# Query tiles ahead of everything on VectorE, scores at once with alternating products, and another choice of three unsplit units in a hybrid decoder layer

## The chip, the cores and the metric

The kernel runs on the 8 NeuronCores of one Trainium2 chip (two dies of four cores). Every core runs the same program on its own 128 prompt tokens, with the 128 before them as keys, and on 8 new tokens of its own sample; no core waits for another. The metric is the device time of the slowest core in microseconds (us), median of several runs.

## What is computed

One layer of a hybrid decoder, in float32. Cut to what matters:

```python
u = rms_norm(x, g_pre) @ w_in + b_in          # 1024 -> q 512, k 128, v 128, up 512, ga 1024, gp 1024
s = q @ k.T * HEAD_DIM**-0.5 + bias           # 8 query heads of 64, 2 kv heads, window of 128, with sinks
p = exp(s - max(s, sink)); p = p / (sum(p) + exp(sink - max))
o = p @ v
z = windowed_mean(up, windows 2, 4, 8, 16) - up;  z = (z @ w_grp) * scale
m = sigmoid(ga) * (o @ w_attn_up) + sigmoid(gp) * (z @ w_pool_up)
h = x + rms_norm(m @ w_out, g_post_mix)
y = h + rms_norm(square(relu(rms_norm(h, g_pre_mlp) @ w_mlp_up)) @ w_mlp_down, g_post_mlp)
```

Outputs are y, and the last keys, values and pooling inputs as new states.

## The kernel before

**Units.** All weights come as 106 units of 128 x 1024 float32 (512 KB), in one fixed order: key, value, four query units (U_Q), four pooling units (U_UP, numbers 6 to 9), sixteen gate units (U_G, from 10), eight mixing units, eight of w_out, 32 of the MLP's first and 32 of its second product. SyncE issues their DMAs in that order into a ring of 12 slots (line 306); unit n waits until unit n - 12 has been used. The bias tile (1 MB) goes in after unit 5 and the board of small inputs after unit 6 (lines 308, 310).

**Split and direct units.** A direct unit (the set DIRECT) is multiplied as it is, in float32: 8 products, each two instructions in the trace (direct_unit, line 859). Any other unit is split first: ScalarE writes its high half as float16 (high, line 442), VectorE the remainder (low, line 577), and TensorE makes three float16 products for each of the 8 pieces, 24 in all (product, lines 850 to 852). Eight pairs of halves are kept.

**Order on each engine.** It is written out by hand. TensorE: key, value, four query units; three transposes of the values (line 921); pooling unit 0; the eight score products (line 931), once all query tiles stand in SBUF; the sample's scores (line 938); pooling units 1 to 3; gate units 0 to 5; transposes of the probabilities (line 954); gate units 6 to 9; probabilities times values (line 970); gate units 10 to 12; the pooling product (line 981); gate units 13 to 15; mixing; w_out (line 1015 for the first three); and the MLP. A unit's PSUM bank is one of three in rotation, so each waits until the unit three before it has been read.

VectorE: scaling of the query tiles (query, lines 627 to 631), with low halves of the pooling units in between; copies of the values (line 650); pooling unit 0's copy to SBUF (up_copy, lines 656, 657); scores plus bias with row maximum (line 667), for heads 0 to 3, then 4 to 7, each half followed by small steps on the statistics (lines 673 to 675); then the sample; then, for each half, the reciprocal of the row sum (lines 691, 692), a low half of a gate unit and an up_copy; then low halves of gate units.

ScalarE: high halves; the exponentials of a half (lines 477, 470) when its statistics are there; then, for each gate unit, its sigmoid (line 490) and the high half of the unit five further on.

GpSimd (POOL): from the reciprocals on, eight multiplications that normalise the probabilities (line 342), then the windowed sums of the pooling branch (lines 354 to 375). The probabilities' transposes wait for the first, the pooling product for the last.

A head is hh = 4 g + i: its kv head g names the 64 partitions ("lane") on which its product contracts (line 931) or writes (line 970).

## Time and profile before

| | us |
|---|---|
| median of 3 runs | 221.2 |
| lowest and highest | 220.57, 221.47 |
| the profiled execution: time | 221.21 |
| the profiled execution: span of its slowest core (core 4) | 219.4 |
| spans of its eight cores, 0 to 7 | 213.2, 217.3, 217.7, 211.2, 219.4, 214.8, 212.0, 217.9 |

Busy in core 4: TensorE 190.6 us (87% of the span), VectorE 163.6 (75%), ScalarE 133.9 (61%), GpSimd 71.1 (32%). The DMA moved 59.54 MB.

The profile shows one execution. Times in it are counted from the start of the span. "PEclk" is the share of full clock that TensorE was granted. In the views by line, the three numbers behind "x" and the count are the shortest, the median and the longest duration in ns, and behind them stand the first and the last start in us.

### The profile page before, as it was taken

What the parts mean: (1) busy time and instruction counts of PE and PEld (TensorE: products, weight loads), DVE (VectorE), ACT (ScalarE), POOL (GpSimd) and SP (SyncE); (2) the same over time, 40 slices, a digit from 0 to 9 for tenths busy, and PEclk for the clock granted to TensorE, in tenths of its full rate; (3) what the DMA queues carried; (4) which work ended last, traced back from release to release, by engine and by line L of the source; (5) the groups of instructions that cost most, each with busy time, mean ns of one, the idle gap of its engine ahead of it and who ended that gap; (6) DMA issues with size and microseconds to landing.
All of it is one profiled execution on the core that took longest, in us unless ns stands there. A gap on an engine that the chain in (4) does not pass through costs nothing.

```text
span 219.4 us, 6065 instructions; the slowest of 8 cores (211.2 to 219.4 us)
## 1 busy us (share of the span) xinstructions
PE 190.6 (87%) x2587; PEld 181.4 (83%) x2587; DVE 163.6 (75%) x237; ACT 133.9 (61%) x195; POOL 71.1 (32%) x67
## 2 busy tenths in 40 slices
PE   1599817999899999899869989999999899999950
PEld 1389816799799999889859988998998899999950
DVE  0569438586888779827974799999999998674734
ACT  2744143877683895325632999898897676646510
POOL 1001300079999930006704980000000312234512
PEclk9999995599999999999997999999999999999995
DMA  6999999937999999709999857999999999997002
GB/s 130 301 345 321 329 347 344 344 138 190 282 314 315 332 335 301 243 0 331 288 286 333 302 193 252 317 288 321 334 336 343 340 347 320 288 318 300 4 0 102
DMA packets 16442, 59.54 MB, mean 271 GB/s; under 512 B 1952, under 2 KB 1952, under 8 KB 16288
## 3 DMA queue, kind: packets, MB, share of 16 engines
q1 hardware_dynamic: 16416, 59.17, 82.8%
q8 instruction: 20, 0.33, 0.7%
q14 instruction: 6, 0.05, 0.1%
HBM read 58.27 MB, written 0.89 MB: 270 GB/s over the span
## 4 chain that ended last, share of the span: by engine, by line
PE 38%; DVE 23%; POOL 13%; DMA 13%; issue 5%; SPq 3%; ACT 3%; DVEq 0%; POOLq 0%; ACTq 0%
DVE w_lo L586 16%; DMA ring<-in_weights 13%; PE ps L850 10%; PE ps L852 10%; PE ps L851 10%; POOL large L342 6%; POOL win L366 3%; PE ps L931 3%; PE ps L1015 2%; SPq L306 2%; DVE large L795 2%; ACT w_hi L442 2%; POOL ext_w L360 1%; DVE w_lo L577 1%; PE ps L859 1%
## 5 line engine op out<-in xcount | busy, mean ns | idle before, releaser
L442 ACT ACTIVATE w_hi<-ring 128x1024 f16<-128x1024 f32 (+1 forms) x64 | 90.8, 1423 | 30.3 <-DMA ring<-in_weights 23.6
L850 PE MATMUL ps<-x_own,w_hi 128*128 128x136 f16 (+1 forms) x416 | 77.7, 228 | 4.5 <-DVE x_own L765 2.0
L851 PE MATMUL ps<-x_own,w_hi 128*128 128x136 f16 (+1 forms) x416 | 77.6, 227 | 0.0
L852 PE MATMUL ps<-x_own,w_lo 128*128 128x136 f16 (+1 forms) x416 | 77.6, 227 | 0.0
L586 DVE SCALAR_TENSOR_TENSOR w_lo<-ring,w_hi 128x2048 f16<-128x2048 f32 x28 | 64.7, 2326 | 7.5 <-ACT w_hi L442 7.5
L577 DVE SCALAR_TENSOR_TENSOR w_lo<-ring,w_hi 128x1024 f16<-128x1024 f32 x36 | 46.1, 1287 | 15.4 <-ACT w_hi L442 15.2
L850 PEld LDWEIGHTS ps<-x_own,w_hi 128*128 128x128 f16 x416 | 41.7, 100 | 6.6 <-issue 2.6
L850 PE MATMUL ps<-large,w_hi 128*128 128x136 f16 x256 | 45.6, 223 | 1.1 <-DVE large L797 1.1
L852 PE MATMUL ps<-large,w_lo 128*128 128x136 f16 x256 | 45.6, 223 | 0.0
L851 PE MATMUL ps<-large,w_hi 128*128 128x136 f16 x256 | 45.6, 223 | 0.0
L851 PEld LDWEIGHTS ps<-x_own,w_hi 128*128 128x128 f16 x416 | 41.6, 100 | 0.1
L852 PEld LDWEIGHTS ps<-x_own,w_lo 128*128 128x128 f16 x416 | 41.6, 100 | 0.0
L850 PEld LDWEIGHTS ps<-large,w_hi 128*128 128x128 f16 x256 | 25.0, 98 | 1.5 <-DVE large L797 1.2
L852 PEld LDWEIGHTS ps<-large,w_lo 128*128 128x128 f16 x256 | 25.0, 98 | 0.0
L851 PEld LDWEIGHTS ps<-large,w_hi 128*128 128x128 f16 x256 | 25.0, 98 | 0.0
L342 POOL TENSOR_SCALAR large<-large,stat 128x256 f32<-128x256 f32 x8 | 13.5, 1698 | 18.8 <-DVE stat L692 18.8
L408 POOL TENSOR_TENSOR total<-sq,total 128x136 f32<-128x136 f32 x6 | 10.9, 1822 | 22.0 <-ACT sq L525 22.0
L408 POOL TENSOR_TENSOR total<-sq,eps_h 128x136 f32<-128x136 f32 x1 | 1.8, 1799 | 42.7 <-ACT sq L525 42.7
L525 ACT ACTIVATE sq<-ps 128x136 f32<-128x136 f32 x16 | 4.3, 272 | 11.5 <-PE ps L1015 5.7
L931 PE MATMUL ps<-board,q_t 64*128 64x256 f32 x16 | 5.7, 651 | 5.8 <-DVE q_s L631 5.8
L859 PE MATMUL ps<-mix,ring 128*128 128x136 f32 x80 | 10.0, 282 | 0.8 <-DVE branch L753 0.8
L859 PEld LDWEIGHTS ps<-mix,ring 128*128 128x128 f32 x80 | 9.5, 190 | 1.3 <-issue 1.3
(164 smaller groups left out, 289.5 us busy)
## 6 DMA issues: line engine op xcount, KB each, us to landing
ring<-in_weights SPq DMA_DIRECT2D x106, 512.0 KB, 9.1
x<-in_x_t SPq DMA_DIRECT2D x2, 528.0 KB, 6.2
large<-in_bias SPq DMA_DIRECT2D x1, 1024.0 KB, 14.9
out_y_t<-h SPq DMA_DIRECT2D x2, 272.0 KB, 2.2
board<-in_board SPq DMA_DIRECT2D x1, 516.0 KB, 17.6
out_board<-board SPq DMA_DIRECT2D x1, 324.0 KB, 15.5
vec<-in_vectors SPq DMA_DIRECT2D x1, 36.0 KB, 1.9
```

The source lines that it names most:

```text
L306: sp.dma_start(ring[:, n % SLOTS, :], I["weights"][n]).then_inc(w_in[n % SLOTS], 16)
L342: pool.tensor_scalar(prob[:, hh, :], prob[:, hh, :], stat[:, RR, hh:hh + 1], None, ALU.mult).then_inc(normed, 1)
L366: chained(pool.tensor_tensor(dst[:, t:, lo:], src[:, t:, lo:], src[:, t:, lo - half:EW - half], ALU.add))
L408: chained(pool.tensor_tensor(total[:, :], sq[:, j, 0:R], before[:, :], ALU.add))
L442: act.activation(w_hi[:, i % PAIRS:i % PAIRS + count, :], ring[:, n % SLOTS:n % SLOTS + count, :], ACT.Copy, scale=W_SCALE).then_inc(hi_r, ...
L577: dve.scalar_tensor_tensor(out=w_lo[:, i % PAIRS, :], in0=ring[:, n % SLOTS, :], scalar=W_SCALE, in1=w_hi[:, i % PAIRS, :], op0=ALU.mult, ...
L586: dve.scalar_tensor_tensor(out=w_lo[:, i:i + 2, :], in0=ring[:, q:q + 2, :], scalar=W_SCALE, in1=w_hi[:, i:i + 2, :], op0=ALU.mult, op1=AL ...
L850: pe.matmul(out, wh, ah, start=first, stop=False)
L851: pe.matmul(out, wh, al, start=False, stop=False)
L852: return pe.matmul(out, wl, ah, start=False, stop=last)
L859: mm = pe.matmul(out, slot(n, k), rhs(k), start=k == 0, stop=k == KD - 1)
L931: mm = pe.matmul(ps[:, 4 + hh // 2, (hh % 2) * 2 * WIN:(hh % 2 + 1) * 2 * WIN], q_t[lane, i, :], k_t[lane, 0:2 * P], start=True, stop=True)
```

## The change

The set of direct units holds the first three pooling units in place of the first three gate units. VectorE scales all four query tiles one behind the other, and its low halves of gate units 0 to 2, which are new, come behind the statistics and reciprocals. TensorE makes the scores ahead of pooling unit 0, in an order that alternates between the two kv heads; the semaphore `scored` then counts in the order of SCORED_AT. The wait for `kv_r` of 3, which is the new keys' copy on the board, moves behind the scores. The products of probabilities and values alternate in the same way. On ScalarE the high half of pooling unit 3 goes behind both halves of the exponentials.

```diff
-DIRECT = {U_K, U_V, U_Q, U_G, U_G + 1, U_G + 2} | set(range(U_OUT, U_M))
+DIRECT = {U_K, U_V, U_Q, U_UP, U_UP + 1, U_UP + 2} | set(range(U_OUT, U_M))
+HEAD_ORDER = [g * GRP + i for i in range(GRP) for g in range(KVH)]
+SCORED_AT = (1, 3, 2, 4)
 # ScalarE
-            for n in range(U_UP + PT_ + AHEAD_G):
+            for n in range(U_UP + 2):
                 high(n)
             chained(act.activation(warm[:, :], eps[:, :], ACT.Exp))
-            high(U_G + AHEAD_G)
...
                 exps(GRP * half, GRP * half + GRP)
-                high(U_G + AHEAD_G + 1 + half)
+                high(U_UP + 2 + half)
...
-            for n in range(U_G + AHEAD_G + 3, U_G + LEAD):
+            for n in range(U_G, U_G + LEAD):
                 high(n)
 # VectorE
             low(U_Q + 3)
-            query(0)
+            for i in range(QT):
+                query(i)
             low(U_UP)
-            query(1)
-            low(U_UP + 1)
-            query(2)
-            low(U_UP + 2)
-            query(3)
...
-            low(U_UP + 3)
...
-            up_copy(0)
             dve.wait_ge(bias_in, 16)
...
-                    dve.wait_ge(scored, b + 1)
+                    dve.wait_ge(scored, SCORED_AT[b])
...
-                low(U_G + half)
-            up_copy(1)
+                low(U_UP + 1 + half)
+                up_copy(half)
...
+            low(U_UP + 3)
             for half in range(2):
...
-                low(U_G + 2 + half)
+                low(U_G + half)
                 up_copy(2 + half)
...
-            for n in range(U_G + 4, U_G + G_TURN + LEAD):
+            for n in range(U_G + 2, U_G + G_TURN + LEAD):
                 low(n)
 # TensorE
-            own_unit(U_UP, 0)
             pe.wait_ge(freed["D"], order[U_Q + QT - 1])
-            pe.wait_ge(kv_r, 3)
-            for hh in range(HEADS):
+            for hh in HEAD_ORDER:
...
+            own_unit(U_UP, 0)
             pe.wait_ge(v_turned, 2)
+            pe.wait_ge(kv_r, 3)
...
-            for hh in range(HEADS):
-                g, i = hh // GRP, hh % GRP
-                lane = slice(g * HD, (g + 1) * HD)
+            for i in range(GRP):
                 for c in range(2):
-                    pe.matmul(ps[lane, 4, i * P:(i + 1) * P], v_rows[:, c, lane], prob_t[:, hh, c, :], start=c == 0, stop=c == 1)
+                    for g in range(KVH):
+                        lane = slice(g * HD, (g + 1) * HD)
+                        pe.matmul(ps[lane, 4, i * P:(i + 1) * P], v_rows[:, c, lane], prob_t[:, g * GRP + i, c, :],
+                                  start=c == 0, stop=c == 1)
```

high and low return at once for a unit in DIRECT, so `low(U_UP)`, `low(U_UP + 1)` and `low(U_UP + 2)` do nothing in the new kernel.

## Rows read from the trace of the kernel before

**Rows 1.** The page, chain of work that ended last, shares by engine.
```profile
PE 38%; DVE 23%; POOL 13%; DMA 13%; issue 5%; SPq 3%; ACT 3%; DVEq 0%; POOLq 0%; ACTq 0%
```

**Rows 2.** Span and mean granted TensorE clock of a core.
```profile
core 0: 213.2 us, clock 0.975
...
core 3: 211.2 us, clock 0.992
core 4: 219.4 us, clock 0.956
```

**Rows 3.** Core 4 by stretch: start:end, length, busy by engine, PEclk, DMA share, GB/s.
```profile
28.00:34.00 6.00, 0.40 (x7) 0.20 (x4) 2.98 (x6) 3.66 (x4) 0.00 (x0) 0.91 1.00 350
34.00:40.00 6.00, 5.78 (x18) 4.37 (x20) 4.90 (x23) 1.61 (x6) 0.00 (x0) 0.50 1.01 336
...
113.50:120.70 7.20, 7.17 (x94) 7.20 (x95) 4.13 (x13) 2.13 (x7) 2.25 (x4) 0.76 1.00 342
```

**Rows 4.** Core 4, one line at a time: the path's milestones.
```profile
L921 PE MATMUL ps<-ident,v_t x3: 272/273/275, 25.3 to 25.6; 128*128 128x128 f32 x2, 128*8 128x128 f32 x1
L342 POOL TENSOR_SCALAR large<-large,stat x8: 934/1856/2131, 45.0 to 57.0; 128x256 f32<-128x256 f32 x8
L954 PE MATMUL ps<-ident,large x16: 272/273/327, 56.3 to 58.9; 128*128 128x128 f32 x16
L970 PE MATMUL ps<-large,board x32: 272/273/323, 65.1 to 68.2; 128*64 128x128 f32 x32
L981 PE MATMUL ps<-z,board x16: 174/266/377, 73.7 to 75.3; 128*128 128x128 f32 x8, 128*128 128x8 f32 x8
L1015 PE MATMUL ps<-mix,ring x48: 279/279/355, 92.0 to 97.5; 128*128 128x136 f32 x48
```

**Rows 5.** Core 0, one line at a time.
```profile
L921 PE MATMUL ps<-ident,v_t x3: 272/273/274, 26.8 to 27.0; 128*128 128x128 f32 x2, 128*8 128x128 f32 x1
L342 POOL TENSOR_SCALAR large<-large,stat x8: 932/1856/2126, 40.7 to 52.7; 128x256 f32<-128x256 f32 x8
L1015 PE MATMUL ps<-mix,ring x48: 279/279/354, 87.7 to 93.2; 128*128 128x136 f32 x48
```

**Rows 6.** Core 3, the normalising line.
```profile
L342 POOL TENSOR_SCALAR large<-large,stat x8: 922/1670/2491, 39.0 to 49.6; 128x256 f32<-128x256 f32 x8
```

**Rows 7.** Timeline of TensorE, core 4: scores; three float32 gate units.
```profile
34.22 5.66 PE L931 MATMUL ps<-board,q_t 64*128 64x256 f32 x16 [5.82 <-DVE q_s L631]
...
46.43 5.77 PE L859 MATMUL ps<-sq,ring 128*128 128x136 f32 x48
```

**Rows 8.** Timeline of TensorE, core 3: parts of the scores, two windows.
```profile
31.52 1.13 PE L931 MATMUL ps<-board,q_t 64*128 64x256 f32 x4 [3.00 <-DVE q_s L631]
...
32.71 0.92 PE L931 MATMUL ps<-board,q_t 64*128 64x256 f32 x6
```

**Rows 9.** Timeline of VectorE, core 4: last query tile, scores of heads 4 to 7, a pooling copy, a reciprocal's sum.
```profile
33.69 0.34 DVE L630 TENSOR_SCALAR q_t<-ps,scaled 128x128 f32<-128x128 f32 x1
...
39.20 0.42 DVE L667 CUSTOM_DVE_ANT_0 large<-ps,large 128x256 f32<-128x256 f32 x1
...
41.00 0.16 DVE L675 TENSOR_SCALAR stat<-stat 128x4 f32<-128x4 f32 x1
...
43.47 0.37 DVE L656 TENSOR_SCALAR ext<-ps,vec 128x143 f32<-128x143 f32 x1 [2.31 <-PE ps L852]
...
44.54 0.14 DVE L691 TENSOR_TENSOR stat<-stat 128x4 f32<-128x4 f32 x1
```

**Rows 10.** Timeline of ScalarE, core 4: first half of exponentials, from its start to the next high half.
```profile
39.38 0.21 ACT L477 ACTIVATE stat<-stat 128x4 f32<-128x4 f32 x1 [4.38 <-DVE stat L675]
...
41.46 1.04 ACT L442 ACTIVATE w_hi<-ring 128x1024 f16<-128x1024 f32 x1
```

**Rows 11.** Timeline of VectorE, core 3: low halves back to back.
```profile
46.31 6.37 DVE L577 SCALAR_TENSOR_TENSOR w_lo<-ring,w_hi 128x1024 f16<-128x1024 f32 x5
```

**Rows 12.** Timeline of GpSimd, core 4: the last step of the pooling sums.
```profile
72.10 1.49 POOL L375 TENSOR_TENSOR z<-mean,ext 128x30 f32<-128x30 f32 x2
```

More of the change, by code:

```diff
@@ L122 @@
 ROT = 3
-AHEAD_G = 2
 G_TURN, G_PV, G_POOL = 6, 10, 13
+HEAD_ORDER = [g * GRP + i for i in range(GRP) for g in range(KVH)]
+SCORED_AT = (1, 3, 2, 4)
 WARM, FILL_SUMS, FILL_H = 6, 8, 24
```

## The prediction

> **What bounds the kernel now.** I read the chain of work first. Its largest share is TensorE, but VectorE and GpSimd carry a third together [rows 1], so no one engine's busy time decides. The second view is the list of cores. They run one program, yet their spans differ by 8 us, and the core with the lowest mean clock is the last [rows 2]. So I asked, line by line, where the cores part. The marks are the value transposes (L921), which close the query units; the first normalisation on GpSimd (L342); the first product of w_out (L1015). Core 4 has them at 25.3, 45.0 and 92.0 us [rows 4], core 0 at 26.8, 40.7 and 87.7 [rows 5]. From L342 to L1015 both take 47.0. From L1015 to the end they take 219.4 - 92.0 = 127.4 and 213.2 - 87.7 = 125.5. What differs is the way from L921 to L342: 19.7 us in core 4, 13.9 in core 0.
>
> Behind L342 the path is GpSimd's. Eight normalisations last 13.4 us in core 4: they start at 45.0, and the transposes that need the last one start theirs by 58.9 [rows 4]. The pooling sums then end at 72.10 + 1.49 = 73.6, and the product that needs them starts at 73.7 [rows 4, 12]. TensorE stands at that product at about the same time, so the two are nearly tied there. From it to L1015 takes 18.3 us of TensorE work.
>
> Ahead of L342, in core 4, TensorE stood still for 5.8 us in front of the scores, waiting for the last query tile [rows 7], which VectorE had queued behind low halves whose weights came late. The clock was granted at full up to the end of that idle stretch and then at 0.50 (1.2 GHz) from 34 to 40 us, while the scores ran [rows 3]. So they took 5.66 us [rows 7]; in core 3 the four first and the later ones ran at full clock [rows 8].
>
> **The change, part by part,** counted from t0, the start of L921, which is 25.3 us in core 4 and 26.8 in core 0 [rows 4, 5]. Nothing ahead of it moves.
>
> Query tiles first. No low half stands between them, so the last query tile is scaled when its product is done, at about t0 + 0.2. From the start of that scaling to the first score product takes 34.22 - 33.69 = 0.53 [rows 7, 9]. Scores start at t0 + 0.7. In core 4 that is 26.0 instead of 34.2.
>
> Alternating scores. In core 3 the first four instructions, all of one kv head, start (1.13 - 0.38) / 3 = 0.25 us apart. Six later ones, where head 4 has come in beside the first kv head, start (0.92 - 0.38) / 5 = 0.11 apart [rows 8]; 0.38 is what one lasts. So products of the two kv heads run side by side. All 16 took 2.9 us there; alternating throughout I take 16 x 0.11 + 0.1 = 1.9. Scores end at t0 + 2.6. Were there no overlap beyond today's it would be t0 + 3.6.
>
> Three pooling units in float32. Three gate units took 5.77 us, or 1.9 each for 136 columns [rows 7]. Pooling units have 152, so 1.9 x 152 / 136 = 2.1. TensorE's sum hardly changes: three units are exchanged for three that are 16 / 136 wider, so the net is under 3 x 0.2 = 0.6, and it falls where TensorE waits. Pooling unit 0 ends at t0 + 4.7. Its weights are there, and so are those of the next two when their turn comes; in core 4, the latest, unit 2's turn is at about t0 + 7, or 32, and unit 3 waits for other things anyway.
>
> VectorE then. The first half of the scores is done before t0 + 4.7, and its exponentials cost nothing, since they run while TensorE is on pooling units 0 and 1. Were the scores late, this cover would go and up to 2.1 us would show. The copy of pooling unit 0 starts when that unit is done: t0 + 4.8, and 0.4 for its two instructions [rows 9], so t0 + 5.2. This copy is a wait that is new in front of the second half. Queued behind it are the second half's statistics, and behind these both the high half of pooling unit 3 on ScalarE and the first reciprocal. The second half takes 41.00 + 0.1 - 39.20 = 1.9 [rows 9], to t0 + 7.1, and 0.2 more until ScalarE starts. Exponentials take 41.46 - 39.38 = 2.1 [rows 10]: t0 + 9.4. Then the high half of pooling unit 3, 1.04 [rows 10], t0 + 10.5, and its low half, which takes 1.2 (five take 6.37 [rows 11]), less 0.1 of drain: t0 + 11.6. From the reciprocal's sum to L342 is 45.0 - 44.54 = 0.45 [rows 4, 9]. **L342 starts at t0 + 12.1,** 37.4 in core 4 instead of 45.0, 38.9 in core 0 instead of 40.7. In core 3, where it started at 39.0 [rows 6], there is little left to gain. TensorE idles 2.3 us ahead of pooling unit 3, from t0 + 9.3.
>
> The three new splits. The low halves of gate units 0 to 2 used not to exist. Those of the pooling units that they replace ran while GpSimd had nothing to do; these run under the normalisations. One normalisation alone takes 0.93 us and beside low halves 1.86 in the median [rows 4]. In core 3, where five low halves ran back to back in 6.37 us [rows 11], two of the normalisations took 2.49 each [rows 6], one for two low halves. VectorE has eleven low halves (gate units 0 to 10) in the stretch instead of eight. ScalarE makes the high halves of gate units 0 to 4 in a row, 1.04 each [rows 10], from t0 + 11 to t0 + 16. On VectorE two low halves with their copies and the sample's steps fill t0 + 12 to t0 + 16; the other nine are back to back, 9 x 1.25 = 11 [rows 11], up to t0 + 27. I take the first three normalisations at 2.0 each, up to t0 + 18; then four at 2.49, up to 28; and the last at 0.5 of remaining time, since low halves have ended: t0 + 28.5. That is 16.4 us instead of 13.4. Bounds: 13.4, if three more low halves cost nothing (core 4's own sum), and 20.6 if every low half adds itself whole: 8 x 0.93 + 11 x 1.2. The same sum for today's eight low halves gives 17.0, against 13.4 measured, so I stay away from that end.
>
> Here a rule of the Trainium skill speaks against the change. "SBUF — State Buffer", section "SBUF: two separate sides", says that VectorE (with two SBUF inputs) and GpSimd share a pair of ports as an exclusive lock, held by whichever starts first for its whole instruction. By that rule the time would be near the upper bound; core 4's 13.4 lies below its sum, so the trace bears the rule out in kind (0.93 alone, up to 2.49 beside) and not in full.
>
> Alternating products with the values. They take 3.1 us [rows 4]; up to half of that goes. It brings nothing: the pooling product three gate units on waits for GpSimd, which comes later than TensorE already. I count zero; it serves as 1.5 us of slack for TensorE. No DMA is added. Pooling units 0 to 2 release their ring slots 1 to 5 us later and gate units 0 to 2 some 9 earlier; the stream had no pause at 28 to 40 us [rows 3], units come at 0.52 MB / 343 GB/s = 1.5 us each, and the gate units concerned are wanted 20 us later. I count zero, at most one unit's 1.5.
>
> **Sum.** The last normalisation ends at t0 + 28.5, the pooling product starts 73.7 - 58.4 = 15.2 later and L1015 another 18.3: t0 + 62.0. Cores with an early t0 are no longer last. Core 0: 26.8 + 62.0 = 88.8 (87.7 before); core 4: 87.3 (92.0 before). To the end another 125.5 to 127.4. The difference is a second half-clock stretch: 0.76 mean in core 4 from 113.5 to 120.7 [rows 3]. With eight cores alike, the last is more likely one that has it; I take 126.8. So 88.8 + 126.8 = 215.6, plus 221.2 - 219.4 = 1.8 around the span: **217.4 us**. The profiled time equals the median, so nothing is corrected. For this case alone: 215.5 to 219.3, by the tail's two values and by a clock fall (below).
>
> **The rivals.**
>
> Less contention (0.17). GpSimd keeps core 4's 13.4 us: 3.0 less, **214.4**. For it: what GpSimd loses per low half today, (13.4 - 8 x 0.93) / 8 = 0.75, is less than 1.2. Against: the 2.49s of core 3, in just such a run of low halves.
>
> The clock falls in the gate stretch (0.13). Gate unit 5's low half is ready by t0 + 21, so TensorE has done that unit by t0 + 23 and then waits for normalisations until t0 + 28.5, with only the first transposes in between. In core 4 an idle stretch of 5.8 us was followed by 0.50 [rows 3, 7]; in core 3 one of 3.0 was not [rows 8]. If it falls for 6 us, as long as in rows 3, the stretch from L954 to L970 (65.1 - 58.9 = 6.2 us [rows 4]) is 3 us longer, less the slack of 1.5 to 1.8; a longer fall costs a little more. I take 1.6: **219.0**.
>
> Slower than before (0.11). Low halves back to back keep GpSimd out nearly wholly. The normalisations then take 20.6 instead of 16.4, 4.2 more, and the idle stretch of TensorE is then nearly 10 us, so the clock falls too, with no slack to take it while GpSimd goes on in parallel: 1.6 more. 217.4 + 4.2 + 1.6 = **223.2**. It is slower than 221.2 once the normalisations take over 20.2 us, or 18.6 with the clock fallen.
>
> No new overlap (0.05). The alternating order does nothing: 1.0 later, **218.4**.
>
> **How the numbers follow.** The forecast has 0.54. A measurement of this kernel can tell about 0.5%, 1.1 us. The forecast, the first and the last rival are faster than 220.1. The clock rival is mostly faster, with a third of it within 1.1 us of 221.2 when both sizes come out high. The slower rival has a margin of its own that falls within. Together: faster 0.78, same 0.11, slower 0.11. The range of 8 in 10 reaches from 214.0, the less-contention case, to 221.3, which leaves out the slower rival.
>
> **What would show it.** L342's first start near t0 + 12.1 in all cores, and the spans closer together than 8 us. No 5.8 us idle ahead of L931, and its 16 instructions within 2 us. L342's longest durations near 2.5 and its eight within 16.4. An idle of TensorE of some 4 us in front of the last transposes. Wrong would be: t0 moved, a half clock in the scores still, L981 following TensorE and not GpSimd, or a DMA wait ahead of pooling units 1 and 2.

## The result, and the profile after the change

| | before | after |
|---|---|---|
| median of the runs on one chip | 221.3 us (8 runs) | 223.5 us (8 runs) |
| ratio, 95% interval | | 1.0087 [1.0063, 1.0111] |
| the profiled execution: time, span of the slowest core | 221.21, 219.4 (core 4) | 223.1, 221.3 (core 4) |
| spans of the eight cores | 211.2 to 219.4 | 216.4 to 221.3 |
| last probability transposes, mean of eight cores | t0 + 29.4 | t0 + 32.3 |
| pooling product, mean | t0 + 44.5 | t0 + 47.3 |
| first product of w_out, mean | t0 + 62.8 | t0 + 65.6 |

The change makes the kernel about 0.9% slower; 217.4 us was forecast. As in the prediction, t0 is the start of the value transposes (now L917). The last three rows of the table are means over the cores, from the same marks as in rows 4. The line numbers of the new kernel: scores L924, normalisations L344 (L342 before), transposes L949, values L965, pooling product L977, w_out L1011, low half L578, pooling sums L356 to L377. In some executions the cores of one die are granted a lower clock and take longer; ratios leave these out, and where too few others remained (e1, e4, e9, e16), the profiled run is given and no ratio.

Core 4 of the kernel after, one line at a time, answering to [rows 4]:

```profile
L917 PE MATMUL ps<-ident,v_t x3: 273/273/274, 26.4 to 26.6; 128*128 128x128 f32 x2, 128*8 128x128 f32 x1
L344 POOL TENSOR_SCALAR large<-large,stat x8: 914/918/11343, 38.6 to 57.1; 128x256 f32<-128x256 f32 x8
L949 PE MATMUL ps<-ident,large x16: 272/418/478, 49.3 to 58.8; 128*128 128x128 f32 x16
L965 PE MATMUL ps<-large,board x32: 272/273/324, 66.3 to 68.0; 128*64 128x128 f32 x32
L977 PE MATMUL ps<-z,board x16: 175/266/357, 73.3 to 74.9; 128*128 128x128 f32 x8, 128*128 128x8 f32 x8
L1011 PE MATMUL ps<-mix,ring x48: 278/279/355, 91.5 to 97.0; 128*128 128x136 f32 x48
```

The first normalisation starts 6.4 us earlier than before (38.6 against 45.0), and nothing of it is left at the transposes (last at 58.8, before 58.9). The second row shows where it went: five of the eight last about 0.92 us, two 1.8, and one 11.34. What lay beside it stands in the timelines of GpSimd and VectorE, core 4 (start, duration):

```profile
38.58 19.47 POOL L344 TENSOR_SCALAR large<-large,stat 128x256 f32<-128x256 f32 x8 [13.15 <-DVE stat L688]
61.81 1.29 POOL L368 TENSOR_TENSOR win<-ext_w 128x660 f32<-128x660 f32 x1
71.43 0.46 POOL L377 TENSOR_TENSOR z<-mean,ext 128x30 f32<-128x30 f32 x2
```

```profile
42.33 10.29 DVE L578 SCALAR_TENSOR_TENSOR w_lo<-ring,w_hi 128x1024 f16<-128x1024 f32 x9
52.54 0.22 DVE L699 TENSOR_SCALAR reach<-root 128x136 f32<-128x136 f32 x1
```

Nine low halves follow each other without a gap from 42.33 to 52.62, 10.29 / 9 = 1.14 us each. The third normalisation started at 42.20 and ended 11.34 us later, behind the last of them:

```profile
42.20 11.34 POOL L344 TENSOR_SCALAR large<-large,stat 128x256 f32<-128x256 f32 x1
```

Every core has such a normalisation, of 10.1 to 11.4 us. For comparison the chain's shares by engine [rows 1], the fast end of the cores [rows 2], the stretches [rows 3], and the waits of TensorE between 30 and 76 us:

```profile
PE 50%; DVE 23%; POOL 9%; DMA 7%; issue 4%; ACT 4%; DVEq 0%; SPq 0%; ACTq 0%; POOLq 0%
```

```profile
core 1: 216.4 us, clock 0.962
...
core 4: 221.3 us, clock 0.963
```

```profile
34.00:40.00 6.00, 3.83 (x44) 3.61 (x43) 4.06 (x14) 6.00 (x16) 1.42 (x1) 1.00 0.99 343
50.00:59.00 9.00, 2.88 (x12) 1.90 (x12) 3.76 (x5) 1.93 (x3) 8.84 (x10) 0.77 0.97 311
59.00:73.20 14.20, 14.20 (x212) 13.56 (x211) 10.48 (x12) 8.45 (x14) 13.58 (x18) 0.91 0.83 267
113.50:120.70 7.20, 5.61 (x68) 5.64 (x69) 5.54 (x17) 2.83 (x8) 0.84 (x2) 0.76 1.02 313
```

```profile
PE ps L949 <- POOL large L344: 6.2, 3, 4.6
PE ps L846 <- DVE w_lo L578: 2.7, 2, 2.2
```

The half clock in the scores (34 to 40 us, 0.50 before) is gone. In its place TensorE waits 6.2 us for normalisations; from 50 to 59 it is busy for 2.88 of 9 us, its mean clock there is 0.77 (part of the stretch at 1.2 GHz), and 0.91 in the stretch behind. In that one, 59 to 73.2, it is busy all the time: the pooling product now follows TensorE and no longer GpSimd, whose sums ended at 71.43 + 0.46 = 71.9. All eight cores show this half clock, 8.1 us of it on average in the gate stretch, where before none had any. (Cores 5 and 6 also have 3.4 us of it from 38 to 42 us, behind an idle stretch of 2.2 us ahead of pooling unit 3, which is in every core.)

### The profile page after: what moved, and what is told of

Read it like the earlier page. It is cut to its first block, busy times and chain, and to the rows that moved or that the text cites. A ratio compares the mean times of both kernels' runs of the same rounds, so it can differ in the third digit from the quotient of the medians.

```text
span 221.3 us, 6065 instructions; the slowest of 8 cores (216.4 to 221.3 us)
## 1 busy us (share of the span) xinstructions
PE 187.5 (85%) x2587; PEld 178.3 (81%) x2587; DVE 164.1 (74%) x237; ACT 132.8 (60%) x195; POOL 76.9 (35%) x67
## 4 chain that ended last, share of the span: by engine, by line
PE 50%; DVE 23%; POOL 9%; DMA 7%; issue 4%; ACT 4%; DVEq 0%; SPq 0%; ACTq 0%; POOLq 0%
DVE w_lo L587 16%; PE ps L846 12%; PE ps L848 12%; PE ps L847 12%; POOL large L344 9%; DMA ring<-in_weights 4%; PE ps L895 4%; DMA x<-in_x_t 3%; PE ps L855 3%; PE ps L1011 2%; DVE large L791 2%; PE ps L886 2%; ACT w_hi L444 2%; DVE rs L743 1%; PE ps L924 1%
## 5 line engine op out<-in xcount | busy, mean ns | idle before, releaser
L578 DVE SCALAR_TENSOR_TENSOR w_lo<-ring,w_hi 128x1024 f16<-128x1024 f32 x36 | 46.3, 1318 | 9.7 <-ACT w_hi L444 9.6
L344 POOL TENSOR_SCALAR large<-large,stat 128x256 f32<-128x256 f32 x8 | 19.5, 2449 | 13.1 <-DVE stat L688 13.1
L491 ACT ACTIVATE gate<-ps,vec 128x136 f32<-128x136 f32 x16 | 6.0, 375 | 8.0 <-PE ps L848 7.3
```

What stands on the lines that cost most here:

```text
L344: pool.tensor_scalar(prob[:, hh, :], prob[:, hh, :], stat[:, RR, hh:hh + 1], None, ALU.mult).then_inc(normed, 1)
L491: act.activation(gate[:, j, g, :], p[:, 0:R], ACT.Sigmoid, bias=column(V_BG + KD * g + j), scale=unscale(U_G + m)).then_inc(freed["A"], 1)
L578: dve.scalar_tensor_tensor(out=w_lo[:, i % PAIRS, :], in0=ring[:, n % SLOTS, :], scalar=W_SCALE, in1=w_hi[:, i % PAIRS, :], op0=ALU.mult, ...
```

## The experiments

Two theories stood against each other at first. A: GpSimd starves beside low halves that follow each other without a gap. B: the order or the set of direct units costs TensorE time by itself. Later the question was where the time goes that A's cure gives back. Where an expectation names other rivals, it says which.

**e1, a gap behind nine low halves.** VectorE waits for the end of each.

```diff
             for n in range(U_G + 2, U_G + G_TURN + LEAD):
                 low(n)
+                dve.wait_ge(lo_r, SPLIT_NO[n] + 1)
```

> The changed kernel, with one wait more: behind each low half of gate units 2 to 10 VectorE waits until that low half is complete before it starts the next, so that there is a gap of some 0.1 us between them; work and order are the same. Theory A (low halves without a gap keep GpSimd out altogether, as in the 11.3 us normalisation): GpSimd gets in at each gap, no normalisation lasts over 3 us, the eight take 15 to 17 us in place of 19.5, TensorE's idle ahead of the transposes shrinks, 219 to 221.5 us. Theory B (GpSimd loses in proportion to VectorE's work, gaps or not): the eight take 19 to 20.5 us, 223 to 224.5 us.

Measured: profiled run 224.3 us, spans 216.8 to 222.5. The eight normalisations take 12.8 us and none is long; the last transposes are 7 us earlier, at 51.8 in core 4. The time was not won. GpSimd, timeline of core 4, its first window sum; VectorE beside it; the wait of TensorE:

```profile
57.40 5.62 POOL L368 TENSOR_TENSOR win<-ext_w 128x660 f32<-128x660 f32 x1
```

```profile
57.25 4.61 DVE L578 SCALAR_TENSOR_TENSOR w_lo<-ring,w_hi 128x1024 f16<-128x1024 f32 x4
```

```profile
PE ps L978 <- POOL z L377: 5.7, 1, 5.7
```

That sum took 1.29 us in the kernel after and takes 5.62 beside four low halves without a gap. TensorE waits 5.7 us for the pooling sums and then has a half clock of 10.2 us in every core. So A holds on the normalisations, while its 219 to 221.5 us were missed; a cure for them alone moves the starvation to the next work of GpSimd.

**e2, normalisations on VectorE.**

```diff
-                pool.tensor_scalar(prob[:, hh, :], prob[:, hh, :], stat[:, RR, hh:hh + 1], None, ALU.mult).then_inc(normed, 1)
...
                 dve.reciprocal(stat[:, RR, hs], stat[:, RR, hs]).then_inc(stat_r, 1)
+                dve.wait_ge(stat_r, half + 1)
+                for hh in range(GRP * half, GRP * half + GRP):
+                    dve.tensor_scalar(prob[:, hh, :], prob[:, hh, :], stat[:, RR, hh:hh + 1], None, ALU.mult).then_inc(normed, 1)
```

> The changed kernel, with the eight normalisations on VectorE behind each half's reciprocals instead of on GpSimd. Theory A (the normalisations' wait for low halves is what the change lost by): the transposes no longer wait, TensorE runs through from gate unit 0 to the mixing at some 1.43 us a unit, the clock stays full there, L1015's counterpart comes at 80 to 85 us instead of 91.5, 211 to 216 us. Theory C (the loss is the three splits' load on ScalarE and VectorE, or late weights): 220 to 224 us, with TensorE idle ahead of gate units for low halves.

Measured: 225.25 us, ratio 1.0198 [1.0180, 1.0216], slower still, where theory A had expected 211 to 216. VectorE needs 1.14 us for four normalisations, 0.29 each against GpSimd's 0.92. But GpSimd, free of them, stands before the same nine low halves with its next step. Timelines of GpSimd and VectorE, core 4:

```profile
44.50 10.85 POOL L354 TENSOR_SCALAR ext<-ext,vec 128x60 f32<-128x60 f32 x1
```

```profile
44.60 10.29 DVE L575 SCALAR_TENSOR_TENSOR w_lo<-ring,w_hi 128x1024 f16<-128x1024 f32 x9
```

An instruction of 60 columns, 0.44 us in the kernel after, lasts 10.85. TensorE waits 4.8 us for the sums, and the pooling product is at t0 + 45.0. The size of the GpSimd instruction doesn't matter; the run of low halves does.

**e3 and e4, one half of the change each.** e3 is the kernel before with the new DIRECT set, e4 the kernel after with the old set.

> The kernel before with one line changed: pooling units 0 to 2 direct and gate units 0 to 2 split. The old order puts two of the three new low halves ahead of the reciprocals, behind each half's statistics. Theory A: VectorE no longer holds the query tiles back, scores start some 3 us after the value transposes instead of 9 in core 4; low halves under the normalisations are nine and not gapless, so the eight last 13.5 to 16 us: 216 to 219.5 us. Theory D (splitting the gate units costs by itself, wherever the low halves stand): 222 to 225 us.

> The changed kernel with the old set of direct units: pooling units split, gate units 0 to 2 direct; everything else of the change kept. Theory A: only eight low halves stand under the normalisations, paced by ScalarE, so the eight last 13 to 14.5 us; scores start 0.7 us after the value transposes: 215.5 to 219 us. Rival E (the order is what loses, since pooling unit 3's high half comes behind the exponentials and the copy of pooling unit 0 in front of the second half): 221.5 to 224 us.

Measured: e3 222.72 us, ratio 1.0061 [1.0036, 1.0086]; its normalisations take 14.1 to 15.0 us. e4: profiled run 221.4 us; normalisations 11.9 to 13.3, last transposes at t0 + 26.0, pooling product at t0 + 42.5 (after: 47.3), but 20.8 us from there to w_out instead of 18.3, beside 3.4 to 6.8 us of half clock. So both times lie above what theory A gave. The new set alone already costs, and not by late sums: they end at t0 + 42.3 on average (before 44.4). But in core 4 TensorE waits 4.0 us for normalisations (0.7 before), six of the eight cores have 3.4 to 6.8 us of half clock between 52 and 62 us, and TensorE reaches the pooling product at t0 + 45.0 (before 44.5). The new order alone brings that product 2.0 us earlier and loses 2.5 behind it.

**e5 to e8, cures combined.** These ran on another chip, where every kernel, the one before too, was granted a mean clock of only 0.87 to 0.90 and the kernel before took 228.22 us. e5 puts e1's gap behind each low half up to the mixing units. e6 has 70 and 12 small filler products in front of the second group of transposes and of the pooling product. e7 makes the pooling product three gate units later and lets only the second part of the first mixing unit wait for it. e8 is e5 with e7.

```diff
 # e5, e8 (in low)
                                          in1=w_hi[:, i % PAIRS, :], op0=ALU.mult, op1=ALU.subtract).then_inc(lo_r, 1)
+                if n < U_MIX + LEAD:
+                    dve.wait_ge(lo_r, i + 1)
 # e7, e8
-G_TURN, G_PV, G_POOL = 6, 10, 13
+G_TURN, G_PV, G_POOL = 6, 10, 16
```

> The changed kernel, where VectorE waits behind every low half up to the first mixing units until it is complete, not only behind those of gate units 2 to 10. In e1 the transposes came 7 us earlier and the time did not: the first window sum on GpSimd then took 5.62 us beside four low halves in a row, in place of 1.9, and TensorE waited 5.7 us for the pooling sums. Theory A (gapless runs shut GpSimd out, here as there): that sum takes 2 to 2.5 us, the pooling product starts at 66 to 68 us in core 4 and TensorE waits under 3 us for it, 215 to 219 us. Theory B (a gap only moves the loss, GpSimd's work and VectorE's add up): pooling product at 70 us or later, 221 to 224 us.

> The changed kernel, with 70 idle-time products (128 columns, result unused) ahead of the second group of transposes and 12 ahead of the pooling product; nothing else is added or moved. It prices the fall of the clock alone. If the half clock after the wait for the normalisations costs what the trace suggests (pooling product started 1.3 us behind the last pooling sum, in cores with 10.2 us of half clock 2 to 2.5), the clock stays full until 100 us and it gives 220.5 to 222.3 us. If the fall is covered by GpSimd's path, 223 to 224 us.

> The changed kernel, with the pooling product and its copies behind all sixteen gate units instead of behind the thirteenth, and TensorE's wait for them in the mixing between the attention and the pooling part of the first unit. GpSimd's pooling sums get 4 us more. Theory A (GpSimd is late, by the starved normalisations): the normalisations still take 19.5 us, but the late sums no longer stop TensorE: 217.5 to 220.5 us. Theory F (TensorE's half clock and work decide there): 222 to 224 us.

> Both e5's gaps and e7's late pooling product. If starving of GpSimd and the wait on its result are what the earlier scores were lost to, TensorE runs through from the transposes to the mixing, first w_out product at 81 to 84 us: 210 to 215 us, faster than the kernel before. If something else holds the path (late weights, ScalarE's and VectorE's splitting), 217 us or more.

Measured ratios to the kernel before: e5 1.0279 [1.0247, 1.0312], e6 1.0298 [1.0263, 1.0333], e7 1.0323 [1.0274, 1.0373], e8 1.0190 [1.0135, 1.0245]. All lose. Without the kernel after beside them they say little on its 1.0087, only that e8 is best of the four; its ratio rests on two of eight runs. That led to e9 and e10.

**e9 and e10, the kernel after and e5 once more, on one chip at full clock.**

> The changed kernel itself, as the control for the three others on the same chip; three of my runs with gaps or fillers so far were timed on a chip whose clock was 0.87 to 0.90 in every kernel. Both theories: 1.006 to 1.011 times the kernel before, eight normalisations in 19 to 19.5 us, one of them over 10 us, pooling product at about t0 + 47. If the ratio here is more than 0.01 away from 1.0087, the penalty depends on the chip's clock, and only comparisons inside one call count.

> The changed kernel, where VectorE waits for the end of each low half up to the mixing units before it issues the next (the same edit as in e5, now beside the changed kernel). Theory A, GpSimd starves beside low halves that follow each other without a gap, and this alone costs the time: normalisations 12.8 to 13.0 us, the first window sum 2.2 us instead of the 5.6 of e1, last probability transposes at t0 + 25.5, pooling product by t0 + 44, 3 us ahead of the changed kernel, and 219.5 to 220.5 us, ratio to the changed kernel 0.985. Rival B, the time that TensorE gains by it is taken back by VectorE, whose low halves now take 1.36 instead of 1.14 us each, so that the gate units come later, or by a clock fall: pooling product not before t0 + 46, ratio to the changed kernel 0.995 to 1.01.

Measured: e9 223.9 us, its long normalisation 10.8 us, pooling product at t0 + 47.3 as before. e10 225.02 us, ratio to the kernel before 1.0139 [1.0086, 1.0192]. The normalising line and the pooling product of e10, core 4, and the wait:

```profile
L344 POOL TENSOR_SCALAR large<-large,stat x8: 1435/1440/2167, 39.4 to 51.0; 128x256 f32<-128x256 f32 x8
L979 PE MATMUL ps<-z,board x16: 221/391/579, 71.5 to 74.7; 128*128 128x128 f32 x8, 128*128 128x8 f32 x8
```

```profile
PE ps L979 <- POOL z L377: 5.3, 1, 5.3
```

From the fourth on, the normalisations go through one per low half (1.44 us). Yet from the first normalisation to the end of the sums GpSimd takes 32.0 us (39.41 to 71.42), against 33.3 in the kernel after (38.58 to 71.89) and 28.6 before (45.0 to 73.6). The number of low halves in this stretch is 18, 15 and 14 (the first two count one that was already running at its start). With gaps each costs GpSimd less, but more of them lie in the stretch. The last normalisation comes 6 us earlier, the sums only 1 us, TensorE waits for them 5.3 us, and the 16 instructions of the pooling product then run at half clock (median 391 ns against 266). From there to w_out it takes 21.8 us on average over the cores, against 18.3 before and after, as in e1 (21.9) and e2 (21.6). Theory A was right on the normalisations and near on the pooling product (t0 + 44.4), but its 219.5 to 220.5 us fell; rival B was right on the time and on a clock fall, not on the pooling product (t0 + 46 or later).

**e11, low halves of gate units 4 to 10 cut to 8 columns** (most of the remainder of these units is left out of the computation).

```diff
+                wide = 8 if U_G + 4 <= n <= U_G + 10 else D
-                dve.scalar_tensor_tensor(out=w_lo[:, i % PAIRS, :], in0=ring[:, n % SLOTS, :], scalar=W_SCALE,
+                dve.scalar_tensor_tensor(out=w_lo[:, i % PAIRS, 0:wide], in0=ring[:, n % SLOTS, 0:wide], scalar=W_SCALE,
```

> The changed kernel with the low halves of gate units 4 to 10 cut to 8 of their 1024 columns, so that the rest of the remainder is left out of the work (all waits and counts stay). It prices the port load under the normalisations. Theory A: the eight normalisations take 7.5 us of their own and at most two low halves more, 8 to 10.5 us; TensorE loses its waits of 6.2 us for them and the clock stays at full in the gate stretch, so the pooling product starts 6 to 8 us earlier, at t0 + 39 to t0 + 41, and the time is 214 to 217 us. Rival C, TensorE's own work with the three split gate units is the bound and the normalisations hide behind it: normalisations fall to 8 to 10.5 us too, but the pooling product moves by less than 2 us and the time stays over 221.

Measured: 215.95 us, ratio 0.9756 [0.9704, 0.9807]. Core 4:

```profile
L344 POOL TENSOR_SCALAR large<-large,stat x8: 920/944/3266, 38.7 to 49.2; 128x256 f32<-128x256 f32 x8
L978 PE MATMUL ps<-z,board x16: 174/266/377, 65.9 to 67.6; 128*128 128x128 f32 x8, 128*128 128x8 f32 x8
```

The pooling product starts at t0 + 39.1 on average, 8.2 us earlier, and almost no half clock is left in the gate stretch (0.9 us on average). Seven low halves less are worth 8.0 us against the 223.9 of e9 on the same chip. This prices their whole load, on GpSimd and on VectorE itself: the 2.7 us that TensorE waited for low halves go too, and e11 doesn't tell the two apart. TensorE's own work, which is unchanged, is not what ends last.

**e12, the alternation alone,** in the kernel before: score order, `scored` and products with the values as in the change's diff.

> The kernel before with the alternating order of the scores and of the products with the values alone; its order of work and its direct units stay. If the alternation brings what its row says, 16 score instructions take 2.0 us at full clock instead of 2.9, and about 3.9 instead of 5.7 in a core at half clock; the normalisations start 1 to 1.8 us earlier, and the time is 1.0 to 1.8 us lower, ratio 0.992 to 0.996. Rival: the normalisations, starting earlier, only meet more low halves, ratio 0.998 to 1.002.

Measured: 223.09 us, ratio 1.0057 [1.0016, 1.0098]: slower, where both theories had expected faster or the same. The alternation does what it should. TensorE's timeline and its wait, core 4, then the stretches up to and behind the pooling product:

```profile
31.45 2.00 PE L931 MATMUL ps<-board,q_t 64*128 64x256 f32 x16 [2.45 <-DVE q_s L631]
...
58.31 1.97 PE L970 MATMUL ps<-large,board 128*64 128x128 f32 x32
```

```profile
PE ps L982 <- POOL z L375: 3.1, 1, 3.1
```

```profile
58.00:68.50 10.50, 7.41 (x119) 6.96 (x116) 9.89 (x9) 6.29 (x11) 10.11 (x10) 1.00 0.97 326
68.50:90.00 21.50, 20.78 (x280) 20.61 (x281) 13.26 (x26) 11.57 (x17) 2.82 (x4) 0.84 0.79 255
```

TensorE reaches the pooling product earlier than the sums do, waits 3.1 us, and the next stretch has a mean clock of 0.84. It takes 21.5 us where the kernel before takes 18.3. All eight cores have such a half clock, of 3.4 to 6.8 us. The sums end 1.4 us earlier than before on average, TensorE is there some 4 us earlier, and the way behind is 2.7 us longer. The edit alternates both the scores and the products with the values, so it doesn't price one of them alone.

**e13, e14: normalisations off GpSimd, and gaps.** e13 is e2 with e10's gaps. e14 has the gaps and the normalisations on ScalarE, four each ahead of the high halves of gate units 0 and 1.

```diff
 # e14
+                if n < U_G + 2:
+                    half = n - U_G
+                    act.wait_ge(stat_r, half + 1)
+                    for hh in range(GRP * half, GRP * half + GRP):
+                        act.activation(prob[:, hh, :], prob[:, hh, :], ACT.Copy, scale=stat[:, RR, hh:hh + 1]).then_inc(normed, 1)
                 high(n)
```

> The changed kernel with both edits: the normalisations on VectorE (as in e2) and a gap behind each low half (as in e10). In e2 GpSimd's next work, the pooling sums, starved in the place of the normalisations (one 60-column instruction of 10.85 us). Theory A, GpSimd starves only where low halves follow each other without a gap, and its eight normalisations are off its queue: no GpSimd instruction over 2.5 us, last step of the pooling sums near t0 + 40, which TensorE reaches later than that, pooling product at t0 + 39 to t0 + 42, and 215 to 219 us. Rival D, GpSimd pays the same total for low halves wherever they lie: last step of the sums after t0 + 43, pooling product not earlier than in e10 (t0 + 44.4), and 222 us or more.

> The changed kernel with the gaps of e10 and the normalisations on ScalarE, four ahead of the high half of gate unit 0 and four ahead of that of gate unit 1. Each takes about 0.45 us, 3.6 in all, so ScalarE's high halves and with them the low halves of the gate units come 3.6 us later. Theory A: pooling product as in e13 within 1 us, time 215 to 219 us. Rival: the high halves' delay reaches TensorE, which then waits for low halves in the first gate units and loses up to 3.6 us, 219 to 222 us.

Measured: e13 218.28 us, ratio 0.9848 [0.9791, 0.9904]; e14 221.06 us, ratio 1.0000 [0.9966, 1.0035]. e13, core 4: the GpSimd step that lasted 10.85 in e2 and the last of the sums, then the milestones of TensorE:

```profile
45.37 1.62 POOL L354 TENSOR_SCALAR ext<-ext,vec 128x60 f32<-128x60 f32 x1
...
62.92 2.44 POOL L374 TENSOR_TENSOR z<-mean,ext 128x30 f32<-128x30 f32 x2
```

```profile
L951 PE MATMUL ps<-ident,large x16: 272/273/275, 52.4 to 54.1; 128*128 128x128 f32 x16
L979 PE MATMUL ps<-z,board x16: 174/266/356, 68.6 to 70.2; 128*128 128x128 f32 x8, 128*128 128x8 f32 x8
L1013 PE MATMUL ps<-mix,ring x48: 279/279/354, 86.9 to 92.4; 128*128 128x136 f32 x48
```

The sums end at 62.92 + 2.44 = 65.4, 3.2 us ahead of TensorE. It waits for GpSimd nowhere, and no core has half clock between 44 and 80 us; three have 3.4 us of it from 39 to 43. Each edit alone lost (e2 1.0198, e10 1.0139), both together win: the gap is worth 6.4 us at the end of the sums (t0 + 45.0 in e2, t0 + 38.6 here), and the moved normalisations keep the gap from merely spreading the same load. The rival of a fixed total for GpSimd falls. In e14 the last transposes come at t0 + 31.3 instead of 27.3, as ScalarE's high halves wait behind the normalisations, and all cores have 3.4 to 6.8 us of half clock between 42 and 52 us; its rival was right (221.1).

**e15, the kernel before with normalisations on ScalarE; e17, the kernel before with e13's two edits.** e15 puts all eight ahead of the high half of gate unit 5.

> The kernel before, with its order of work and its low halves as they are, and the normalisations on ScalarE ahead of the high half of gate unit 5. Theory A predicts from e2 that the pooling sums starve instead: one of their first steps lasts several us beside low halves without a gap, the last step comes at most 4 us earlier than before, and with TensorE idle ahead of it the clock falls: ratio 0.99 to 1.01. Rival: the normalisations were the whole cost, ratio 0.96 to 0.98.

> The kernel before with the two edits of e13 (a gap behind each low half, normalisations on VectorE) and nothing of the change. If the change's order is worth its 6 to 8 us of earlier scores once GpSimd is neither starved nor on the path, this is slower than e13 by 1 to 3 us in the slowest core, whose scores still wait for a query tile behind low halves: 219 to 221 us, ratio 0.990 to 1.000. Rival: the two edits carry the whole gain of e13 and the change nothing, ratio 0.980 to 0.988.

Measured: e15 220.31 us, ratio 0.9940 [0.9911, 0.9969]; the sums end at t0 + 34.6, no step of them starves, but TensorE reaches the pooling product only at t0 + 43.7. Its six low halves from 47.83 on take 10.28 us, 1.71 each with their pauses, and the theory, which expected a starved step there, was wrong, though its range for the time held. e17 219.85 us, ratio 0.9928 [0.9881, 0.9975]; w_out at t0 + 61.6, in e13 at t0 + 60.1. So of the 1.5% that e13 gains on the kernel before about half belongs to the two edits alone and the rest to the change, whose early scores then show. The two intervals overlap from 0.9881 to 0.9904, so this split is likely and not sharp.

**e16, e6's kernel again, on a chip at full clock.**

> The changed kernel with small products that write a bank nobody reads, 70 ahead of the second group of probability transposes and 12 ahead of the pooling product, so that TensorE is busy in its idle stretches. It prices the clock fall by itself; the same fillers in the first place were timed in e6 on a chip with a low clock, without the changed kernel beside them. If the fall costs what the working took (1.6 us): no half clock in the gate stretch, normalisations still 19 to 19.5 us, 221.5 to 222.5 us, ratio to the kernel before 1.000 to 1.004. Rival: the fall costs nothing, since GpSimd is what TensorE waits for, ratio 1.007 to 1.012.

Measured: profiled run 225.2 us, spans 217.8 to 223.3. The half clock of the gate stretch fell from 8.1 to 3.8 us on average, not to nothing, and the pooling product stayed at t0 + 47.7, as the fillers take TensorE's time too. It doesn't price the clock by itself; that remains open.

## Why the prediction was wrong, point by point

**L342 at t0 + 12.1: right.** 38.6 - 26.4 = 12.2 in core 4, 12.2 in core 0 (38.1 - 25.9). So were its parts: 0.25 us of idle ahead of the scores, all 16 in 2.00 us (1.9 forecast), pooling units in float32 at 2.3 and 2.2 us each (2.1 forecast). The spans lie 4.9 us apart instead of 8.2.

**"That is 16.4 us instead of 13.4": the step that failed.** The eight normalisations took 19.5 us in core 4. The forecast gave four of them two low halves each (2.49), by core 3's row of five back to back [rows 6, 11]. But that row was not back to back. Here are its last four low halves one at a time, and the two normalisations of 2.49, which began and ended inside it (VectorE and GpSimd, core 3, kernel before):

```profile
47.66 1.21 DVE L577 SCALAR_TENSOR_TENSOR w_lo<-ring,w_hi 128x1024 f16<-128x1024 f32 x1
48.80 1.41 DVE L577 SCALAR_TENSOR_TENSOR w_lo<-ring,w_hi 128x1024 f16<-128x1024 f32 x1
50.13 1.21 DVE L577 SCALAR_TENSOR_TENSOR w_lo<-ring,w_hi 128x1024 f16<-128x1024 f32 x1
51.27 1.41 DVE L577 SCALAR_TENSOR_TENSOR w_lo<-ring,w_hi 128x1024 f16<-128x1024 f32 x1
```

```profile
47.09 2.49 POOL L342 TENSOR_SCALAR large<-large,stat 128x256 f32<-128x256 f32 x1
49.56 2.49 POOL L342 TENSOR_SCALAR large<-large,stat 128x256 f32<-128x256 f32 x1
```

The starts are 1.35, 1.14, 1.33 and 1.14 us apart (6.37 / 5 = 1.27 on average), as VectorE stood right behind ScalarE's high halves there, and a normalisation got through at every second one. The merged row hid this. In the kernel after, nine starts are 1.14 apart throughout, and one normalisation waited for all that were left. (19.47 - 8 x 0.92) / 11 low halves = 1.10 us each: every low half added itself whole, the upper bound of 20.6 all but reached. I had stayed away from that end because the same sum gave 17.0 for today's 13.4. That comparison was unsound too, as a timeline of VectorE in core 4 of the kernel before shows (in brackets the pause ahead of a low half, and ScalarE's high half that ended it):

```profile
49.88 1.23 DVE L577 SCALAR_TENSOR_TENSOR w_lo<-ring,w_hi 128x1024 f16<-128x1024 f32 x1 [0.82 <-ACT w_hi L442]
51.74 1.22 DVE L577 SCALAR_TENSOR_TENSOR w_lo<-ring,w_hi 128x1024 f16<-128x1024 f32 x1 [0.63 <-ACT w_hi L442]
53.59 1.23 DVE L577 SCALAR_TENSOR_TENSOR w_lo<-ring,w_hi 128x1024 f16<-128x1024 f32 x1 [0.63 <-ACT w_hi L442]
55.01 1.23 DVE L577 SCALAR_TENSOR_TENSOR w_lo<-ring,w_hi 128x1024 f16<-128x1024 f32 x1 [0.20 <-ACT w_hi L442]
```

VectorE had caught up with ScalarE there, and in each pause a normalisation went through. The change let ScalarE make five high halves ahead, which closed the pauses. With gaps put in by hand, e10 shows (12.97 - 7.36) / 9 = 0.62 us per low half. I had counted low halves where I should have asked if a pause lies between them.

**The clock: the rival's, not the forecast's.** All eight cores fell. The slower rival, with a chance of 0.11, described it: normalisations towards 20.6, TensorE idle, clock fallen, 223.2 against 223.5 measured; its point of decision with a fallen clock was 18.6 us, and 19.5 lies beyond it. The trace behind the fall shows TensorE busy for 14.20 of 14.20 us at 0.91; 14.20 x 0.09 = 1.3 us were lost there, near the 1.6 assumed. In cores 0, 2 and 7, with 10.2 us of half clock, TensorE came 2.5 to 2.7 us behind the sums, in core 4 1.4. So the product followed TensorE, which the prediction had named as a sign of being wrong. The forecast had also misread the clock of rows 3: the fall began at 32.9 us, inside the idle stretch (0.91 from 28 to 34), and its 6 us was the length of a window. In core 4 of the kernel before it goes on to 43.1:

```profile
40.00:42.00 2.00, 2.00 (x17) 1.61 (x14) 1.09 (x7) 2.00 (x8) 0.00 (x0) 0.50 1.01 348
42.00:44.00 2.00, 2.00 (x25) 2.00 (x24) 0.53 (x3) 2.00 (x9) 0.00 (x0) 0.72 1.02 360
```

**The sum.** Pooling product in core 4 forecast at t0 + 43.7, measured 73.3 - 26.4 = 46.9. The 3.2 are 3.1 of normalisations and 0.1 of a later start, less 1.4 that the sums won (13.8 us from 58.1 to 71.9, 15.2 forecast), plus 1.4 by which TensorE, with its clock down, came behind them. From there 18.3 us to w_out, as forecast. The slowest core had w_out at 91.5 instead of 88.8: 2.7 us.

**The tail of 126.8: a second term mis-sized.** The slowest core took 221.3 - 91.5 = 129.8 us from there, 3.0 more. 2.7 + 3.0 = 5.7 is the whole error of the profiled run (223.1); the median lies 0.4 higher. The mean over cores was 127.7, before 126.6; in the experiments at full clock it was 127.1 to 127.8, and its maximum 128.7 to 130.6. With eight cores level, the last is the one with the longest tail, and I had taken a value inside the spread, not its end. A part of it goes with the half clock: of the 120 cores in these traces, 71 have none in the tail and take 126.8 us on average, 47 have 3.4 us of it and take 128.1. But core 3 of the kernel after took 128.3 without any; what sets the rest wasn't tried.

**The values "bring nothing": not settled.** They took 3.33 us before (the 3.1 was from first to last start) and take 1.97. In the kernel after, where the pooling product followed TensorE, this was no longer slack but time won there, and without it the kernel after might have been slower still; no run tried it. e12, where both alternations stand in the kernel before, is 0.57% slower, with TensorE idle in front of the pooling product and a half clock behind.

**The port rule.** In the kernel after a GpSimd instruction of 0.92 us took 11.3 us beside nine instructions of VectorE. The Trainium skill ("SBUF — State Buffer", section "SBUF: two separate sides") says that the shared ports are an exclusive lock that the instruction which starts first holds to its end, and that the other is fully blocked. By that the sum comes near my upper bound, as it did. One of the trace's numbers goes further: the wait lasted over nine instructions and not one. The records' starts don't show the first one winning either: GpSimd's starts at 42.20, 0.13 us ahead of the row's first low half (42.33), and in e2 0.10 ahead (44.50 and 44.60). In e10, with VectorE waiting for each end, one GpSimd instruction passed per low half.

## What to carry to other kernels

Where VectorE runs instructions with two SBUF inputs in a row and GpSimd has work with a due time, ask for the longest row without a pause, by the starts of single instructions and not by a merged row, and price GpSimd by the whole row. Pauses help only if GpSimd has less to do besides: move its short work to VectorE and put a wait behind each instruction of the row, together (e13, 218.3 us, the best full computation here). And before an engine is made faster, look at which wait it then stands at, since TensorE's idle time came back as a half clock.

## What the runs showed of the hardware

- A GpSimd instruction beside VectorE's low halves without a pause ended only behind the last: 11.34 us beside nine (10.29), 10.85 for 60 columns beside nine, 5.62 beside four (4.61). With VectorE waiting for the end of each low half, one GpSimd instruction of 0.92 went through per low half, every 1.44 us.
- A multiplication of 128x256 float32 by a column took 0.29 us on VectorE (four in a row in 1.14) and 0.92 on GpSimd.
- Alternating between the two halves of the contraction or output rows, 16 score instructions took 2.00 us (2.96 before, in core 3 at full clock) and 32 of the values 1.97 (3.33 before).
- In e1, e2, e10 and e12 an idle stretch of TensorE of 3.1 to 5.8 us ahead of the pooling product went with 1.2 GHz for 3.4 to 10.2 us in every core; in e13 no idle stretch and no 1.2 GHz came up there. The idle stretch of 2.2 us ahead of pooling unit 3 in e13 was followed by 1.2 GHz for 3.4 us in three cores and not in five.
